# MLA groups overlapped: query pieces spread over the first attention steps, the next keys beside the last

### Which function is being tuned?

```python
def mla_mixer(hc, hx, row, col, w_in, q_norm_g, w_uq, kv_norm_g, w_ukv, w_out):
    def project(h, rotate):
...
        cq, ckv, kr, gate = split_last(h @ w_in, (MLA_Q_RANK, MLA_KV_RANK, MLA_ROPE, MLA_WIDTH))
        q = (rms_norm_2(cq, q_norm_g) @ w_uq).reshape(b, n, MLA_HEADS, MLA_NOPE + MLA_ROPE)
        kv = (rms_norm_2(ckv, kv_norm_g) @ w_ukv).reshape(b, n, MLA_HEADS, MLA_NOPE + MLA_V)
...
        if rotate:
            q_rope = axial_rope(q_rope, row, col)
            kr = axial_rope(kr, row, col)
        k = jnp.concatenate([k_nope, jnp.broadcast_to(kr, (b, n, MLA_HEADS, MLA_ROPE))], axis=-1)
...
    oc = attention_blocks(qc, kc, vc)
    ox = attention_blocks(qx, jnp.concatenate([kc, kx], axis=1), jnp.concatenate([vc, vx], axis=1))
    def out(o, gate):
...
        return (o.reshape(b, n, MLA_WIDTH) * jax.nn.silu(gate)) @ w_out
```

### What does the change do?

Of a group's twelve pieces, nine are now made ahead (six keys and the queries of tiles 0, 4 and 1; in the first group two of the queries come first). The queries of tiles 5, 2 and 3 are made inside the first attention steps: product, copy, rotation, transposition and split each at a fixed step. The first four pieces of the next group stand in the last four steps of an attention, so the values have two buffers, an even and an odd one. The products get fixed PSUM banks (keys 0 and 2, queries 4, 5 and 6; transposed pieces 1, 3 and 7), and the first two value products share bank 6. The two weight splits of the next group move to steps 5 and 7. The split of the gated outputs begins in the last steps of the fourth attention. The diff, cut; the VectorE and ScalarE programs are composed as the TensorE program is:

```diff
@@ -512,13 +512,16 @@
         self.mla_qT, self.mla_kT = (split(f"mla_{n}", [NOPE + LROPE, 4, 768]) for n in ("qT", "kT"))
...
-        self.mla_v = place("mla_v", [P, T, 4, LV])
+        v_odd = place("mla_v", [P, T, 4, LV])
         among = lambda name, shape, col: self.view(name, shape, self.cst_at + col * 4)
         behind = lambda name, part, off: self.view(name, [P, 768], self.hx_at - 4 * UNIT * 4 + part * UNIT * 4 + off)
         slot = 2 * (self.ukv_slot % 2)
         self.mla_prob = [place(f"mla_prob{j}", [P, 768]) for j in range(2)] + [among("mla_prob2", [P, 768], C_NSEL), behind("mla_prob3", slot, 4096)]
         self.mla_probT = [place(f"mla_probT{j}", [P, 768]) for j in range(2)] + [behind("mla_probT2", slot + 1, 4096)]
+        v_even = [self.view(f"mla_v_even{i}", [P, 3, 4, LV], self.hx_at - 4 * UNIT * 4 + (2 - slot + i) * UNIT * 4 + 1152 * 4) for i in range(2)]
+        self.mla_v = [[v_even[t // 3][:, t % 3, :, :] for t in range(T)], [v_odd[:, t, :, :] for t in range(T)]]
         self.mla_tok = [place("mla_token_tile0", [P, 4, NOPE + LROPE]), among("mla_token_tile1", [P, 4, NOPE + LROPE], C_ATT)]
         assert self.at <= lat_at
...
@@ -2256,13 +2259,8 @@
         turn, bank = Turn(range(8)), {}
         bank["l0"], bank["l1"] = turn.take(T), turn.take(T)
         for g in range(4):
-            bank["uq", g] = turn.take(T)
-            for t in range(T - 1):
-                bank["turn", g, "uq", t] = turn.take()[0]
-            bank["ukv", g] = turn.take(T)
-            bank["turn", g, "uq", T - 1] = turn.take()[0]
-            for t in range(T):
-                bank["turn", g, "ukv", t] = turn.take()[0]
+            bank["uq", g], bank["ukv", g] = [6, 4, 6, 5, 4, 6], [0, 2, 0, 2, 0, 2]
+        turn = Turn(range(8))
         for g in range(2):
             bank["o", g] = turn.take(T)
         bank["gla"] = turn
...
+    def group_tiles(self, g):
+        keys, queries = [("ukv", j) for j in range(T)], [("uq", j) for j in range(T)]
+        return queries[:2] + keys + queries[2:] if g == 0 else keys + queries
+    def tile_of(self, name, j):
+        return self.Q_ORDER[j] if name == "uq" else j
+    def turn_bank(self, name, j):
+        return 7 if name == "uq" else 1 + 2 * (j % 2)
+    def group_steps(self, group, g):
+        for _ in range(self.AHEAD - (self.FIRST if g else 0)):
+            next(group)
+    def pe_group_products(self, q, g):
+        S, product = self.S, {}
         for name, src, w in (("uq", self.cq, 384), ("ukv", self.ckv, 512)):
-            norm = "cq" if name == "uq" else "ckv"
-            for end, t in self.pe_tokens(q, (name, g), [(f"{name}.{g}", 0)], [(src, t) for t in range(T)], w, self.bank[name, g],
-                                         (lambda t: [(S.mla_act, (g, "uq", t))]) if name == "uq" else (lambda t: [(S.mla_v, (g, t))]),
-                                         self.need_norm(q, norm)):
-                if late:
-                    self.pe_group_turn(q, g, *late)
-                late = (name, t)
-        self.pe_group_turn(q, g, *late)
...
+    def pe_group(self, q, g, product):
+        tiles = self.group_tiles(g)
+        for n in range(self.AHEAD):
+            next(product[tiles[n][0]])
+            if n:
+                self.pe_group_turn(q, g, *tiles[n - 1])
+            yield
+    def pe_group_turn(self, q, g, name, j):
+        S, b, t = self.S, self.turn_bank(name, j), self.tile_of(name, j)
+        z = self.mla_tok[self.group_tiles(g).index((name, j)) % 2]
         if name == "ukv":
             q.wait_ge(S.mla_v, (g, t))
         elif t < XT:
...
+    def token_free(self, q, g, n):
+        if n < 2 and g == 0:
+            return
+        before, i = (g, n - 2) if n >= 2 else (g - 1, 2 * T + n - 2)
+        name, j = self.group_tiles(before)[i]
+        q.wait_ge(self.S.turned, (before, name, self.tile_of(name, j)))
...
     def act_group(self, q, g):
...
-        self.act_group_turn(q, g, *late)
+            q.wait_ge(self.S.rope_key, T - 1)
+            self.act_split(q)
+        for n in range(self.AHEAD):
+            self.act_group_copy(q, g, n)
+            if n:
+                self.act_group_turn(q, g, *self.group_tiles(g)[n - 1])
+            yield
+    def act_group_copy(self, q, g, n):
+        S, (name, j) = self.S, self.group_tiles(g)[n]
+        z, t, bank = self.mla_tok[n % 2], self.tile_of(name, j), self.ps[:, self.bank[name, g][j], :]
+        q.wait_ge(*self.made((name, g), j))
+        self.token_free(q, g, n)
+        if name == "uq":
+            q.e.activation(z[:, :, :], bank[:, 0:384].rearrange("p (h d) -> p h d", h=4), ACT.Copy).then_inc(*S.mla_act.of((g, "uq", t)))
+        else:
+            b4 = bank.rearrange("p (h d) -> p h d", h=4)
+            q.e.activation(z[:, :, 0:NOPE], b4[:, :, 0:NOPE], ACT.Copy).then_inc(*S.mla_act.of((g, "ukv", t)))
...
+            self.dve_split(q)
+        for n in range(self.AHEAD):
+            late = n and self.group_tiles(g)[n - 1]
+            if late and n == self.AHEAD - 1:
+                self.dve_group_turn(q, g, *late)
+            self.dve_group_token(q, g, n)
+            if late and n < self.AHEAD - 1:
+                self.dve_group_turn(q, g, *late)
+            yield
+    def dve_group_token(self, q, g, n):
+        S, (name, j) = self.S, self.group_tiles(g)[n]
+        z, t = self.mla_tok[n % 2], self.tile_of(name, j)
+        if name == "uq":
+            if t < XT:
+                q.wait_ge(S.mla_act, (g, "uq", t))
+                self.dve_axial(q, z[:, :, NOPE:], z[:, :, NOPE:], t, 4, S.token, (g, "uq", t))
+        else:
+            b4 = self.ps[:, self.bank["ukv", g][j], :].rearrange("p (h d) -> p h d", h=4)
+            self.token_free(q, g, n)
+            q.e.tensor_copy(z[:, :, NOPE:], self.krot[:, t, :].unsqueeze(1).broadcast_to([P, 4, LROPE])).then_inc(*S.token.of((g, "rope", t)))
+            q.wait_ge(S.mla_act, (g, "ukv", t))
+            q.e.tensor_copy(self.mla_v[g % 2][t], b4[:, :, NOPE:]).then_inc(*S.mla_v.of((g, t)))
+    def dve_group_turn(self, q, g, name, j):
+        S, b, t = self.S, self.turn_bank(name, j), self.tile_of(name, j)
         hi, lo = self.turned_tile(name, t)
         q.wait_ge(S.turned_hi, (g, name, t))
         q.e.scalar_tensor_tensor(lo, self.ps[0:96, b, :].rearrange("p (h t) -> p h t", h=4), 1.0, hi.bitcast(F32), ALU.mult,
...
-    def pe_mla_attention(self, q, g):
+    def pe_mla_attention(self, q, g, product, following):
         n = len(self.ALL)
         for s in range(n + 4):
             if s < n:
                 self.pe_mla_scores(q, g, s)
+            if s in self.TURN_AT:
+                self.pe_group_turn(q, g, "uq", self.TURN_AT[s])
+            if s in self.PRODUCT_AT:
+                next(product["uq"])
             if 3 <= s < n + 3:
                 self.pe_mla_turn(q, g, s - 3)
             if s >= 5 and s % 2:
                 self.pe_mla_values(q, g, (s - 5) // 2)
+            if s >= n and following:
+                next(following)
...
+    def value_bank(self, u):
+        return 6 if u < 2 else 6 + u % 2
...
-    def act_mla_attention(self, q, g):
+    def act_mla_attention(self, q, g, following):
         n = len(self.ALL)
         for s in range(n + 4):
+            if s in self.TURN_AT:
+                self.act_group_turn(q, g, "uq", self.TURN_AT[s])
             if 3 <= s < n + 3:
                 self.act_mla_turn(q, g, s - 3)
             if s < n:
                 self.act_mla_exp(q, g, s)
+            if s in self.COPY_AT:
+                self.act_group_copy(q, g, T + self.COPY_AT[s])
+            if s >= n:
+                next(following)
+            if s == 5 or s == 7 and g < 3:
+                self.act_split(q)
...
@@ -2646,6 +2693,14 @@
                 self.dve_mla_turn(q, g, s - 3)
             if s >= 6 and s % 2 == 0:
                 self.dve_mla_values(q, g, (s - 6) // 2)
+            if s in self.ROTATE_AT:
+                self.dve_group_token(q, g, T + self.ROTATE_AT[s])
+            if s in self.LOWER_AT:
+                self.dve_group_turn(q, g, "uq", self.LOWER_AT[s])
+            if n <= s < n + 4:
+                next(following)
+            if s == 5 or s == 7 and g < 3:
+                self.dve_split(q)
...
-    def act_mla_output(self, q):
+    def act_output_upper(self, q):
         S = self.S
         for k in range(KT):
             q.wait_ge(S.mla_scores, (3, len(self.ALL) - 1))
             q.wait_ge(S.mla_out, (k // 2, T * (k % 2) + T - 1))
             q.e.activation(self.mla_oT.hi[:, k, :], self.mla_gate[:, k, :], ACT.Copy).then_inc(*S.turned_hi.of(k))
+            yield
+    def dve_output_lower(self, q):
+        S = self.S
+        for k in range(KT):
+            q.wait_ge(S.turned_hi, k)
+            q.e.tensor_tensor(self.mla_oT.lo[:, k, :], self.mla_gate[:, k, :], self.mla_oT.hi[:, k, :].bitcast(F32),
+                              ALU.subtract).then_inc(*S.turned_lo.of(k))
+            yield
...
@@ -3478,9 +3545,11 @@
```

(75 more changed lines are left out.)

### Where does the old version spend its time?

The page is one execution under the profiler, slowest core; times in us unless marked ns, Lnnn a source line. Parts: engine busy times, 40 slices in busy tenths (PEclk is TensorE's granted clock), DMA queues, the critical chain, the costliest instruction groups (busy, mean ns, idle before and its releaser), DMA issues.

```text
span 2547.0 us, 31408 instructions
## 1 busy us (share of the span) xinstructions
PE 2405.4 (94%) x12615; PEld 1926.8 (76%) x12615; DVE 1266.7 (50%) x2559; ACT 1017.6 (40%) x1841; POOL 367.4 (14%) x429
## 2 busy tenths in 40 slices
PE   7999999999999999999999999899999999899767
PEld 5767778877778867777887777698777777788546
DVE  4454665443343445556443433623565654462584
ACT  3344323433222244423442332443554552373662
POOL 1012000100001012100100001500422343101230
PEclk9999999999999999999999999899999999999889
DMA  4212222333432222222324335120000003122001
GB/s 160 77 65 75 83 75 99 108 113 136 150 132 100 90 77 71 71 83 75 137 91 161 112 136 174 44 76 27 10 19 26 22 14 109 35 90 75 33 9 50
DMA packets 104865, 209.38 MB, mean 82 GB/s; under 512 B 11225, under 2 KB 18280, under 8 KB 104592
## 3 DMA queue, kind: packets, MB, share of 16 engines
q1 hardware_dynamic: 92736, 168.31, 19.9%
q0 software_dynamic: 11984, 39.06, 4.6%
HBM read 205.21 MB, written 2.15 MB: 81 GB/s over the span
## 4 chain that ended last, share of the span: by engine, by line
PE 81%; DVE 9%; ACT 6%; issue 2%; POOL 1%; DMA 1%; SPq 0%; DVEq 0%; ACTq 0%; POOLq 0%
PE ps L737 23%; PE ps L739 22%; PE ps L738 22%; PE ps L2578 2%; PE ps L2595 2%; DVE w_lo L710 2%; ACT w_hi L699 1%; PE ps L2034 1%; PE ps L1316 1%; PE ps L1338 1%; PE ps L2462 1%; PE ps L1689 1%; PE ps L1326 1%; ACT gla_Qt L3188 1%; PE ps L907 1%
## 5 line engine op out<-in xcount | busy, mean ns | idle before, releaser
L710 DVE TENSOR_TENSOR w_lo<-w_stage,w_hi 128x1024 fp32r<-128x1024 f32 (+4 forms) x328 | 373.6, 1181 | 533.4 <-ACT w_hi L699 531.1
L699 ACT ACTIVATE w_hi<-w_stage 128x1024 fp32r<-128x1024 f32 (+4 forms) x328 | 313.4, 1004 | 453.7 <-PE ps L739 453.7
L737 PE MATMUL ps<-hx_hi,w_hi 128*128 128x512 f32 (+2 forms) x1080 | 427.9, 396 | 2.7 <-DVE hx_lo L872 2.7
L739 PE MATMUL ps<-hx_hi,w_lo 128*128 128x512 f32 (+2 forms) x1080 | 415.7, 385 | 0.0
L738 PE MATMUL ps<-hx_lo,w_hi 128*128 128x512 f32 (+2 forms) x1080 | 415.7, 385 | 0.0
L737 PEld LDWEIGHTS ps<-hx_hi,w_hi 128*128 128x128 f32 (+1 forms) x1080 | 202.1, 187 | 59.5 <-issue 18.9
L739 PEld LDWEIGHTS ps<-hx_hi,w_lo 128*128 128x128 f32 (+1 forms) x1080 | 202.1, 187 | 42.8
L738 PEld LDWEIGHTS ps<-hx_lo,w_hi 128*128 128x128 f32 (+1 forms) x1080 | 202.5, 187 | 41.0 <-issue 1.4
L737 PE MATMUL ps<-w_hi,hx_hi 128*128 128x512 f32 (+1 forms) x512 | 205.3, 401 | 4.9 <-DVE hx_lo L1036 4.9
L737 PE MATMUL ps<-w_hi,hidden_hi 128*128 128x512 f32 x512 | 202.8, 396 | 0.0
L738 PE MATMUL ps<-w_lo,hidden_hi 128*128 128x512 f32 x512 | 200.0, 391 | 0.0
(11 more groups left out here) (471 smaller groups left out, 4216.2 us busy)
## 6 DMA issues: line engine op xcount, KB each, us to landing
w_stage<-in_w_ff SPq DMA_DIRECT2D x64, 1024.0 KB, 5.3
w_stage<-in_w_in SPq DMA_DIRECT2D x44, 1024.0 KB, 5.1
ada_stage<-in_ada_w POOLq DMA_DIRECT2D x24, 1024.0 KB, 5.7
w_stage<-in_gla_w_in SPq DMA_DIRECT2D x12, 1024.0 KB, 5.1
w_stage<-in_w_out SPq DMA_DIRECT2D x8, 1024.0 KB, 5.0
w_stage<-in_mla_w_in SPq DMA_DIRECT2D x6, 1024.0 KB, 5.2
w_stage<-in_w_proj_att SPq DMA_DIRECT2D x4, 1024.0 KB, 5.1
w_stage<-in_w_proj_mlstm SPq DMA_DIRECT2D x4, 1024.0 KB, 5.1
```

The lines of the kernel that those rows point to most:

```text
L699: q.e.activation(hi[:, k, :], self.staged(i)[:, k, :], ACT.Copy).then_inc(*S.w_hi.of(part))
L710: q.e.tensor_tensor(lo[:, k, :], self.staged(i)[:, k, :], hi[:, k, :].bitcast(F32), ALU.subtract).then_inc(*S.w_lo.of(part))
L737: e.matmul(out, a[0], b[0], start=start, stop=False)
L739: return e.matmul(out, a[1], b[0], start=False, stop=stop)
```

### How long did it take before?

| what | value |
|---|---|
| time, median of 3 runs | 2546.89 us (2545.76 to 2547.7) |
| the profiled execution's own time | 2548.75 us |
| its span | 2547.0 us |
| PE busy | 2405.4 us (94%) |
| DVE busy | 1266.7 us (50%) |
| ACT busy | 1017.6 us (40%) |
| POOL busy | 367.4 us (14%) |
| PE's share of the chain that ended last | 81% |

### What was predicted before the run?

TensorE was taken to set the pace, losing time at seams between stages. Of about 31 us open, 3 us went to new waits and 2 us stayed at the output seam: 26 us saved, 2521 us, range 2509 to 2534 us.

### Faster or slower?

New time over old: 0.9938, so faster.

The changed kernel takes 2531.62 us (median of 4 runs, 2528.73 to 2536.46), the kernel before 2547.3 us beside it (4 runs, 2545.76 to 2550.58). The ratio is 0.9938, with a 95% interval of 0.9926 to 0.9951: 15.7 us faster by the medians. The profiled execution took 2536.46 us, with a span of 2534.6 us.

The account below looks back on a forecast made before the run.

Parts of the forecast that it names:

- the hole at the start of each attention: First slices of each attention: TensorE idle and slowed, four starts at 5.8 us, 23 us; query products should fill it.
- The overlap of two groups: Drain ending an attention: four key products beside the last steps, against a loss of 1.5 us, three times 4.5 us.
- The seam before the output product: After the last attention's drain: 3.7 us lost before the output product, of which 2 us were left standing.
- The 31 us that were called open: TensorE's idle time and missing clock at attention starts and drains, about 31 us open to the change; no arithmetic removed.
- short new waits, about 3 us in all: Inside attentions: products alternating between two banks and fillers sharing banks with probabilities cost about 3 us in all.
- a steady slice, 5.04 us busy of 8: Steady attention slice: VectorE busy 5.04 and ScalarE 4.97 us of 8, so added copies, rotations and splits fit on average.
- The rival told of, 2588 us: Mixed attention steps: ScalarE and VectorE queues delay maxima and exponentials, 72 us against the 31, 2588 us; slower given 0.03.

### Why was the prediction right in direction and too large in size?

Measured: 15.7 us faster (ratio 0.9938, interval 0.9926 to 0.9951), 2531.62 us. Forecast: 26 us faster, 2521 us, range 2509 to 2534 us.

- **The main cause of the gain, rightly named: the hole at the start of each attention is filled by query products.** Before, TensorE was busy 5.67 us of the 8 us slice at 1788 us, and the next slice ran at a granted clock of 0.50; after, 7.62 us, and 1.00 in both. With all query products put back ahead of the attention, and the rest of the change kept, the kernel took 2547.09 us beside 2548.18 us before (ratio 0.9991, 0.9978 to 1.0004): by the median of ten executions no gain is left, though two of them, with a mean clock of 0.983 and 0.984 instead of 0.977 to 0.980, took 2537 and 2539 us. The weight splits stay inside the attention in this run, so the filling is shown to be needed for the gain; its price alone is not measured.
- **The overlap of two groups gives a part, as forecast.** In the drain of the first attention, its last steps with little left to do, TensorE's busy time in the slice at 1844 us went from 6.49 to 7.76 us. With the next group's keys put back behind the last step the kernel took 2537.5 us (ratio 0.9961), about 6 us of the gain lost. The losses of these two runs do not add up to the gain, since the splits stay inside the attention in both.
- **The seam before the output product gave more than was counted.** The forecast let 2 of its 3.7 us stand and gave the clock behind it no price. TensorE's wait there fell from 4.0 to 1.2 us, and the next slice, at a clock of 0.59 before (2.9 us), is at 1.00. No run puts back this part alone.
- **The 31 us that were called open were counted low, and part of the error cancels.** The forecast added up what TensorE lost at the starts and ends of the attentions. The starts were priced at 23 us from two of the four, at a mean of 5.8 us. All four, counted alike with two slices each, lose 27.2 us before. TensorE's schedule can give up that much: with six of the weight splits inside the attentions cut to 8 columns a row, and the low part of one query piece made a step earlier, the kernel took 2516.05 us, 32.6 us under the 2548.63 us of before. That run leaves out work of VectorE and ScalarE, so it does not show that a complete kernel gets there. The measured time lies near the upper end of the range; that it is no further up owes something to this undercount.
- **The step that failed: "short new waits, about 3 us in all".** The main one is a long wait in each attention, some 12 us after its start: 13.3 us idle in the slices of the slump, and the missing clock behind it worth 8.7 us, 22 us together. This is the main reason why the gain is 15.7 and not 26 us. Another new wait, of a query transposition ahead of the attention, grew from 0.9 to 4.5 us in all. The forecast judged VectorE by a steady slice, 5.04 us busy of 8, and found that the added work fits on average. It did not look at the one step where rotation and split both stand ahead of the next maximum; there VectorE is busy 6.6 to 7.2 us of 8.
- **What makes that wait, shown by runs.** VectorE works in order. In step 5 it rotates the last query piece, then goes straight on to make the low part of the next weights (1.42 us, 2.36 us in the fourth group), and reaches the low part of an earlier query piece in step 6. That one frees the only bank for query transpositions, and TensorE stands for 2.9 us (3.8 us in the fourth group). With the splits cut to 8 columns the wait was 1.7 us in the three groups concerned and still 3.8 us in the fourth; 2526.54 us. With the low part made ahead of the split, splits kept, it broke in the first attention into waits of 1.5, 0.9 and 0.8 us; 2528.39 us. With both, 2516.05 us: by ratios 17 us faster than the changed kernel, where the two edits alone gave 4 and 7 us, each known to about 5 us. The idle time from 1764 to 2108 us says the same: 27.1 us in the changed kernel, 25.6 and 23.1 us with one edit, 18.8 us with both.
- **The splits stall at both places tried in an attention.** Moved to steps 10 and 13 they left the query transpositions 6.7 us of wait instead of 13.0, but the transpositions of the probabilities waited 15.6 us instead of 2.6, and the kernel took 2537.59 us, about 6 us slower than the changed one. Before the change the same splits stood between the attentions, where GpSimd divides nothing and no maximum waits behind them.
- **A contention that the forecast had not in it.** GpSimd begins to divide the probabilities (1.5 us) just after VectorE has started the rotation, whose four small products took 1.75 us instead of 0.49. Put ahead of the reciprocal that starts the division they took 0.50 us, but then the weight split met the division and took 1.84 us instead of 1.42, and the time was 2535.98 us. The Trainium skill ("SBUF — State Buffer", section "SBUF: two separate sides") calls the pair of ports that the two engines share an exclusive lock; that agrees. By that rule, an order that only puts another operation with two SBUF inputs beside the division passes the block on; so it was in the one order tried. Whether an order with other work beside the division would help was not tried.
- **The rival told of, 2588 us,** in-order queues late by 2 us in some nine steps of each attention, named the right mechanism at far too large a size: it bites around steps 5 to 8, not in all mixed steps.
- **Left open:** how much of the 17 us would remain with the splits computed, but outside the attention. That was not tried, and the double buffering of the weights limits it: the next query weights can be split only after the last query product, which is now in step 4, and the next key weights are needed at step 24. What the fallen clock alone cost is also open: it differs between executions of one kernel.

### What carries over to other kernels?

When work moves into a stage whose engines are "half busy", add it up step by step on each in-order queue, and find what TensorE needs next behind it; the average of a steady slice says nothing on the one step that gets several additions. Free a resource with a single copy, here one bank for the transpositions, ahead of bulky work that nobody waits for; alone that gave little here (4 us, not certain), together with six of the bulky operations cut 17 us. Count the clock too: in the profiled execution the waits of about 3 us came with two thirds as much again in lost clock. Filling the start of a pipeline with independent products did pay, and so it is worth counting every start and seam before the change, not two of them.

### What did the runs show of the hardware?

- Two subtractions of 16 and 8 columns a row took 1.31 us while GpSimd divided and 0.24 us while it did not: here a small VectorE operation with two SBUF inputs lasted as long as what was left of GpSimd's division.
- The same wait did not always cost clock, and the same kernel did not always run at one mean clock. With the splits cut, TensorE waited 1.7 us at the same place of three attentions; the granted clock of the slice at 1804 us in the first was 0.79, in the second no slice fell below 1.00, in the third two slices had 0.93 and 0.86. What decides it no run here shows. With all query products ahead of the attention, two of ten executions had a mean clock of 0.983 and 0.984 and took 2538.93 and 2537.17 us, the other eight 0.977 to 0.980 and 2545.57 to 2551.5 us. The four executions of the changed kernel spread over 0.3%: 2536.46 and 2530.77 us at 0.981, 2532.48 at 0.983, 2528.73 at 0.986; the clock goes with the time only in part.
